# Hymba-style block on eight cores: the first tile's forget products by pairs of w_ada pieces, key evictions in another order, copies of w_in and the second gate's pieces taken in the first stage

## The chip, the cores and the metric

The kernel runs on the 8 cores of one Trainium2 chip. Each core takes 4 of the 32 sequences, 8192 tokens, and runs the same program; no core waits for another. The metric is the device time in microseconds (us) of the slowest core, as the median of runs.

## The reference, cut to what matters

```python
c_act = silu(c)                                    # (B, 1024)
mod = c_act @ w_ada + b_ada                        # (B, 6*1024)
sh_a, sc_a, gt_a, sh_m, sc_m, gt_m = split(mod, 6)
u = rmsnorm(h, norm_mix_w) * (1 + sc_a) + sh_a
q, f_logit, v, g, p = split(u @ w_in, [512, 1024, 1536, 2048])
o_rec = hgrn2(q, f_logit, v, g, lbs, g_norm_w)     # gated linear recurrence, 4 heads, chunks of 32
o_pool = pool_mixer(p, w_pool, pool_scale)         # trailing means over 2, 4, 8, 16 tokens, then a map
h = h + gt_a * (concat(o_rec, o_pool) @ w_out)
u = rmsnorm(h, norm_mlp_w) * (1 + sc_m) + sh_m
h = h + gt_m * (square(relu(u @ w_up)) @ w_down)
out = rmsnorm(h)
```

All of mod depends on c alone. Its scale and shift of the first sub-layer (sc_a, sh_a) are needed before anything can be projected, its gates (gt_a, gt_m) only when a sub-layer's output is added.

## The kernel before, in words

A core works on 16 tiles of 512 tokens. In steady state the turn of tile t holds the MLP of tile t and the token mixing of tile t+1: TensorE's program writes out by hand how up products (`up_`), down products (`down_`), the projections f, q, g, p (feature-major, `chunk`: 8 matmuls of 128x512) and v (`tok_`), the recurrence (`scores`, `key_tr`, `state_`, `head_out`, `mean_sq`) and the output products (`out_`) follow each other. Tile 0's token mixing and the first part of tile 1's stand ahead of that loop, in a first stage written out by itself. Each engine has one program in fixed order; they meet by semaphores, one for each kind of event, counted by the class `Tally`.

Weights come in pieces of 128 x 2048 bf16, 512 KB in the core's memory. `pieces` lists them in the order of use, `place` gives each its slot: eight slots (`wsl`) used in turn, and in the first stage some more in tiles that are not yet in use. In the first tiles GpSimd's queue loads a piece from its float32 original and converts it on the way (`cast_`, L1739); SyncE's queue copies it back to a bf16 scratch in device memory (`keep`, L1814), and later tiles are loaded from there (`load_`, L1825). A load into a slot waits until the slot's last reader is done (`release`) and, if that piece was to be copied out, until the copy has landed (`kept_l`). w_in is copied out in tile 0, w_out in tile 1, w_up and w_down half in tile 1 and half in tile 2.

w_ada comes in 24 pieces of 256 columns (`ada_`, L1721). Pieces 0 to 3 are sh_a, 4 to 7 sc_a, 8 to 11 gt_a, 12 to 19 sh_m and sc_m, 20 to 23 gt_m. `mod_cols` multiplies a piece with c (16 matmuls of 4 columns, L334); `mod_add` and `mod_A` on VectorE make the modulation of it, and `mod_even` on ScalarE (L1002) and `mod_` on VectorE (L1224) apply it to the transposed rows, half of the eight row blocks each. `mod_gate0` makes the first gate from pieces 8 to 11 in the first stage. The last four pieces go through the ring as pieces of the kind "gate", between w_up's and w_down's of tile 0, and `mod_gate1` (L359) and `gate_add1` make the second gate there.

The first stage in TensorE's order: `mod_cols` 0 and 1, the transposes of tile 0 (L386), `mod_cols` 2 to 7, then f, q, v, p and g of tile 0, and between p and g the scores and key transposes of the four heads; then the 16 states. In GpSimd's order: the rows of tile 0, pieces 0 to 7 of w_ada, the ten pieces of w_in, the rows of tile 1, w_out. SyncE loads the small tensors, waits for the sixth `mod_cols`, loads the first gate's bias as a broadcast to 128 partitions (512 KB, L1805), waits for the first gate, then for `mod_cols` 19, and only then copies out w_in. ScalarE evicts the key transposes (`ev_key`, L916), makes SiLU of g (L881) and the sums of squares and reciprocal roots for tile 1's norm (`sumsq` L974, `rstd` L980 and L983), and copies each state to bf16 (`Sbf_`, L922), which the state update after the next (L1345) waits for.

Of the kernel before, what the change touches and what calls it, by code (L numbers as in the profile page):

```python
# [87 lines left out]
def build_nc():  # L88
# [34 lines left out]
    with ExitStack() as st:  # L123
# [133 lines left out]
        for t in range(NT):  # L257
# [19 lines left out]
        def store_tile(kind, pc):  # L277
            return {"win": 0, "wout": 1, "gate": 0}.get(kind, 1 + pc % 2)
# [4 lines left out]
        def stored(p):  # L283
            return p[0] != "gate" and p[1] == store_tile(p[0], p[2])
# [16 lines left out]
        def ada_at(i):  # L301

            return i if i < 8 else (0, 1, 2, 8, 9, 10, 11, 12, 0, 1, 2, 12)[i - 8]
# [16 lines left out]
        def tensor_program(e):  # L320
# [33 lines left out]
            def mod_gate1(half):  # L354
                w.wait_ge(hid_a, hid_a[0, 28 + half])
                for part in range(2):
                    n = piece("gate", 0, 2 * half + part)
                    for k in range(8):
                        m = e.matmul(V(pb[half], part * 256, [[1, 256]], n=4), lhsT=V(cact, k * 4, [[1, 4]]), rhs=W8(n, k, 0, 256),  # L359
                                     start=k == 0, stop=k == 7, skip_group_check=True)  # L360
                    m.then_inc(adap.mark("g", half, part), 1)
                    release[n] = (adap, ("g", half, part))
# [27 lines left out]
            def chunk(n, off, srcT, bank):  # L390
                for k in range(8):
                    i = e.matmul(pb[bank][:], lhsT=W8(n, k, off, 128), rhs=row(srcT, k), start=k == 0, stop=k == 7)  # L392
                return i

# [41 lines left out]
            def tok_(t, which, j):  # L436
# [6 lines left out]
                elif which == ("p" if t == 1 else "v") and j < 2 or (t, which) == (1, "v") and j >= 2:  # L443
                    w.wait_ge(silu_a, silu_a["g", t, j])
# [181 lines left out]
            def down_(t, hf, kq, j):  # L626
                n = piece("wdn", t, 8 * hf + kq)
                if kq == 0:
                    if hf == 0:
                        w.wait_ge(hid_a, hid_a[t, 28 + j])  # L630
                        if t == 0 and j < 2:
                            w.wait_ge(gate_d, gate_d[1, j])
# [4 lines left out]
                last = 1 if (t, hf, kq) == (0, 0, 0) else 3  # L637
                if j == last or kq == 7:
                    i.then_inc(downp.mark(t, hf, kq, j), 1)
                if j == last:  # L640
                    release[n] = (downp, (t, hf, kq, j))

            def down_all(t, hf, kq):
                for j in (2, 3, 0, 1) if (t, hf, kq) == (0, 0, 0) else range(4):
# [8 lines left out]
            mod_cols(0, 0)  # L653
            mod_cols(1, 0)
            w.wait_ge(small_l["idn"], 16)
            norm_tr(1, 0)
            for i in range(2, 8):
                mod_cols(i, 0)
            for h in range(4):
                f_(0, h)  # L660
# [70 lines left out]
            for j in range(4):  # L731
                tok_(1, "p", j)

            for t in range(NT):
# [84 lines left out]
                if t == 0:  # L819
# [1179 lines left out]
```

## Time and profile before

| | us |
|---|---|
| median of 3 runs | 2827.67 (2827.1 to 2958.67) |
| profiled execution, its own time | 2840.96 |
| its span on the slowest core (core 4) | 2839.4 |
| spans of the 8 cores | 2812.1 to 2839.4 |
| TensorE busy on core 4 | 2728.9 (96%) |
| VectorE, ScalarE, GpSimd busy | 1569.2, 1469.7, 452.2 |

The profile is of one execution. Times in it count from the first instruction of the core named. Busy TensorE is not TensorE at its peak: the clock that the chip grants it, as a share of 2.4 GHz, stands beside the busy time in the views by stretches. An idle time is put down to what came last; idle time of an engine that nobody waits for costs nothing.

### The profile page before, as it was taken

To read this page: it belongs to the slowest core of one execution; us is meant where nothing else is said; L and a number is where in the kernel's file an instruction comes from. 1 tells how busy PE (TensorE), PEld (TensorE's weight loads), DVE (VectorE), ACT (ScalarE), POOL (GpSimd) and SP (SyncE) were. 2 spreads that over 40 slices of the span, in tenths; PEclk is the share of its full clock that TensorE was granted. 3 is DMA by queue.
4 is the path that set the end of the run, shared out by engine and by line. 5 is a ranking of instruction groups with operands and counts; after the bars stand their busy time and mean duration, and the time that the engine had idled before them with its cause. 6 is when DMAs were issued, how large, how long until landed. Compare 5 with 4: busy or idle time off the path is not lost.

```text
span 2839.4 us, 46959 instructions; the slowest of 8 cores (2812.1 to 2839.4 us)
## 1 busy us (share of the span) xinstructions
PE 2728.9 (96%) x15632; PEld 1322.9 (47%) x15632; DVE 1569.2 (55%) x3090; ACT 1469.7 (52%) x2577; POOL 452.2 (16%) x564
## 2 busy tenths in 40 slices
PE   4699899999999999999999999999999999999998
PEld 2354354454544445454444545444454544445443
DVE  3646455465665646566564656556465655656522
ACT  4645265473654637465463746546374554627341
POOL 2201014021110303011030301203030120303000
PEclk9788999999999999999999999999999999999999
DMA  9868889988656667564766757476565657666553
GB/s 176 144 134 146 182 191 231 216 220 250 218 181 214 211 181 242 159 230 169 213 215 178 249 153 232 169 221 206 179 234 172 217 183 228 201 178 215 158 181 107
DMA packets 267667, 552.64 MB, mean 195 GB/s; under 512 B 140444, under 2 KB 140700, under 8 KB 267432
## 3 DMA queue, kind: packets, MB, share of 16 engines
q1 hardware_dynamic: 223368, 390.52, 44.2%
q0 software_dynamic: 44064, 159.11, 23.4%
q8 instruction: 132, 2.16, 0.3%
q14 instruction: 103, 0.84, 0.1%
HBM read 525.63 MB, written 57.70 MB: 205 GB/s over the span
## 4 chain that ended last, share of the span: by engine, by line
PE 87%; DMA 6%; issue 3%; ACT 2%; DVE 2%; POOL 0%; ACTq 0%; DVEq 0%; SPq 0%; another core or an unknown queue 0%; POOLq 0%
PE pb L392 43%; PE pb L636 28%; PE pb L609 8%; PE pb L457 4%; DMA wsl<-w_down 3%; DMA hidT<-w_ada 1%; DMA wsl<-w_out 1%; PE pb L516 1%; PE pb L535 1%; ACT pb L943 1%; DMA wsl<-wout_s 1%; DMA wsl<-w_up 1%; PE pb L531 0%; PE pb L476 0%; PE pb L386 0%
## 5 line engine op out<-in xcount | busy, mean ns | idle before, releaser
L392 PE MATMUL pb<-u2T,wsl 128*128 128x512 bf16 x4192 | 958.3, 383 | 5.0 <-ACT u2T L1002 4.0
L636 PE MATMUL pb<-wsl,hidT 128*128 128x512 bf16 x4096 | 900.0, 380 | 9.7 <-DMA wsl<-w_down 9.1
L392 PEld LDWEIGHTS pb<-u2T,wsl 128*128 128x128 bf16 x4192 | 405.1, 98 | 482.0 <-issue 43.6
L636 PEld LDWEIGHTS pb<-wsl,hidT 128*128 128x128 bf16 x4096 | 397.9, 98 | 490.4 <-issue 24.2
L947 ACT ACTIVATE hidT<-pb 128x512 bf16<-128x512 f32 x512 | 302.0, 596 | 257.0 <-DVE pb L1223 232.3
L392 PE MATMUL pb<-ucT,wsl 128*128 128x512 bf16 x1888 | 428.4, 382 | 2.7 <-ACT vtok L911 2.7
L1219 DVE TENSOR_TENSOR pb<-pb,gbc 128x512 f32<-128x512 f32 x256 | 177.3, 697 | 377.9 <-PE pb L636 305.5
L1345 DVE SCALAR_TENSOR_TENSOR S<-S,decs,pb 128x128 f32<-128x128 f32 x1024 | 287.0, 343 | 59.0 <-PE pb L516 31.9
L1223 DVE TENSOR_SCALAR pb<-pb 128x512 f32<-128x512 f32 x256 | 178.0, 696 | 225.6 <-PE pb L392 225.5
L392 PEld LDWEIGHTS pb<-ucT,wsl 128*128 128x128 bf16 x1888 | 183.7, 98 | 217.8 <-issue 14.6
L1711 POOL DMA_DIRECT2D out<-xh x60 | 32.4, 542 | 1325.1 <-DVE xh L1421 1323.1
L922 ACT ACTIVATE Sbf<-S 128x512 bf16<-128x512 f32 x256 | 160.5, 628 | 132.6 <-DVE S L1345 130.1
L974 ACT ACTIVATE Et<-xh 128x1024 bf16<-128x1024 f32 x60 | 62.8, 1047 | 306.5 <-DVE xh L1219 306.4
L609 PE MATMUL pb<-wsl,ucT 128*128 128x512 bf16 x960 | 212.9, 383 | 8.2 <-DMA wsl<-w_out 8.0
L943 ACT ACTIVATE pb<-pb 128x512 f32<-128x512 f32 x256 | 151.0, 590 | 30.5 <-PE pb L392 30.4
L974 ACT ACTIVATE xn<-xh 128x1024 bf16<-128x1024 f32 x72 | 76.0, 1055 | 172.0 <-DVE xh L1219 172.0
L1219 DVE TENSOR_TENSOR xh<-xh,pb 128x512 f32<-128x512 f32 x256 | 163.7, 679 | 0.8
L1219 DVE TENSOR_TENSOR rsb<-pb,rsb 128x512 f32<-128x512 f32 x64 | 44.2, 691 | 196.4 <-ACT rsb L934 196.4
L609 PEld LDWEIGHTS pb<-wsl,ucT 128*128 128x128 bf16 x960 | 94.5, 99 | 124.1 <-issue 13.0
L457 PE MATMUL pb<-wsl,ucT 128*128 128x256 bf16 x960 | 111.1, 275 | 0.2 <-DVE vtok L1274 0.2
L1236 DVE TENSOR_TENSOR_SCAN xn<-scanm_t,ta 128x512 f32<-128x512 bf16 x62 | 74.0, 1214 | 62.8 <-ACT ta L890 62.8
L457 PEld LDWEIGHTS pb<-wsl,ucT 128*128 128x128 bf16 x960 | 94.2, 99 | 18.6 <-issue 0.7
(184 smaller groups left out, 2420.1 us busy)
## 6 DMA issues: line engine op xcount, KB each, us to landing
wsl<-wup_s SPq DMA_DIRECT2D x216, 512.0 KB, 5.5
wsl<-wdn_s SPq DMA_DIRECT2D x216, 512.0 KB, 4.6
wsl<-win_s SPq DMA_DIRECT2D x140, 512.0 KB, 4.9
xh<-x POOLq DMA_DIRECT2D x64, 512.0 KB, 7.2
out<-xh POOLq DMA_DIRECT2D x60, 512.0 KB, 6.5
wsl<-wout_s SPq DMA_DIRECT2D x56, 512.0 KB, 3.9
wsl<-w_up POOLq DMA_DIRECT2D x40, 512.0 KB, 12.3
wsl<-w_down POOLq DMA_DIRECT2D x40, 512.0 KB, 15.1
```

The source lines that it names most:

```text
L392: i = e.matmul(pb[bank][:], lhsT=W8(n, k, off, 128), rhs=row(srcT, k), start=k == 0, stop=k == 7)
L457: i = e.matmul(V(pb[tok_bank(t, which, j)], half * 256, [[1, 256]]), lhsT=V(uc(t), k * TT + j * 128, [[1, 128]]), rhs=W8(n[half], k, 0, 25 ...
L609: i = e.matmul(pb[bank][:], lhsT=V(uc(t), k * TT + j * 128, [[1, 128]]), rhs=W4(n, k % 4), start=k == 4, stop=k == 3)
L636: i = e.matmul(pb[j][:], lhsT=V(hidT, k * TT + j * 128, [[1, 128]]), rhs=W4(n, k % 4), start=k == 0, stop=k == 31)
L922: e.activation(out=row(Sbf, (16 * t + c + 1) % 5), in_=row(S32, (c + 1) % 2), func=AF.Copy).then_inc(Sbf_a.mark(t, c), 1)
L943: e.activation(out=pb[m % 4][:], in_=pb[m % 4][:], func=AF.Relu).then_inc(relu_a.mark(t, m), 1)
L947: e.activation(out=row(hidT, m), in_=pb[m % 4][:], func=AF.Square).then_inc(hid_a.mark(t, m), 1)
L974: e.activation(out=dump, in_=rows, func=AF.Square, accum_out=V(ss, r * 4 + j % 2, [[1, 1]])).then_inc(norm_a.mark("s", which, t, j), 1)
L1219: return e.tensor_tensor(out=o, in0=a, in1=b, op=op)
L1223: return e.tensor_scalar(out=o, in0=a, scalar1=s1, scalar2=None, op0=o0)
L1236: e.tensor_tensor_scan(out=bb_(t, h, 0, [[1, TT]]), data0=scanm[:], data1=ta_(t, h), initial=0.0, op0=ALU.mult, op1=ALU.add).then_inc(head ...
L1345: i = e.scalar_tensor_tensor(out=V(S32, (c + 1) % 2 * TT + h * 128, [[1, 128]]), in0=V(S32, c % 2 * TT + h * 128, [[1, 128]]), scalar=V(de ...
```

## The change

It has four parts.

1. Tile 0's start. w_ada's pieces are loaded in the order 0, 4, 1, 5, then two pieces of w_in (2 and 3, the forget columns of heads 0 to 3), then 2, 6, 3, 7. For each pair p (piece p of the shift, 4 + p of the scale) `mod_cols` runs, the new `mod_first(p)` on VectorE makes two row blocks' modulation and for odd p applies it, ScalarE applies it for even p, and the new `f_first(p)` on TensorE adds those two row blocks' share to the forget products of heads 0, 1 and 2. Head 3's follow as before. The results of `mod_cols` go to bank 3 in place of 0. The broadcast of the first gate's bias waits for the second g product in place of the sixth `mod_cols`.
2. ScalarE: the first two sums of squares of tile 1, their reciprocal roots and the third key eviction stand ahead of the four SiLUs of g.
3. The second gate: pieces 20 to 23 are loaded like the others of w_ada, into places that pieces 16 to 19 leave, and multiplied between and behind the pooling products of tile 1 into banks 6 and 7. Tile 1's third and fourth v products wait for the two additions. The kind "gate" leaves the ring.
4. SyncE copies w_in's pieces out once tile 1's second forget product is done, ahead of the first gate's row and the second gate's bias.

```diff
-                pieces += U + [("gate", 0, i) for i in range(4)]
+                pieces += U
...
-            return i if i < 8 else (0, 1, 2, 8, 9, 10, 11, 12, 0, 1, 2, 12)[i - 8]
+            return i if i < 8 else (0, 1, 2, 8, 9, 10, 11, 12, 0, 1, 2, 12, 0, 1, 2, 3)[i - 8]
...
+            def mod_gate1(i):
+
+                r, half, off = ada_at(i), (i - 20) // 2, i % 2 * 256
+                w.wait_ge(ada_l[r], ada_l[r][i])
+                w.wait_ge(silu_a, silu_a["g", 1, 2 + half])
+                for k in range(8):
+                    m = e.matmul(V(pb[6 + half], off, [[1, 256]], n=4), lhsT=V(cact, k * 4, [[1, 4]]),
+                                 rhs=ada_view(i, k * 256, [[1, 256]]), start=k == 0, stop=k == 7, skip_group_check=True)
+                m.then_inc(adap.mark(i), 1)
...
+            def f_first(p):
+
+                if p % 2 == 0:
+                    w.wait_ge(mod_a, mod_a[1, 0, 2 * p + 1])
+                else:
+                    w.wait_ge(mod_d, mod_d[1, 0, 2 * p + 1])
+                for h in range(3):
+                    n = piece("win", 0, 2 + h // 2)
+                    for k in (2 * p, 2 * p + 1):
+                        i = e.matmul(pb[f_bank(0, h)][:], lhsT=W8(n, k, (h % 2) * 128, 128), rhs=row(uc(0), k), start=k == 0, stop=k == 7,
+                                     skip_group_check=True)
...
+                    if (t, which) == (1, "v"):
+                        w.wait_ge(gate_d, gate_d[1, j - 2])
...
+            for p in range(1, 4):
+                w.wait_ge(set_d, set_d["m0", p - 1])
+                mod_cols(p, 3)
+                mod_cols(4 + p, 3)
+                f_first(p - 1)
+            f_first(3)
+            f_(0, 3)
...
-                if t == 0:
-                    mod_gate1(0)
-                    mod_gate1(1)
...
+            def mod_first(p):
+
+                both = [[32, 2], [4, 2], [1, 4]]
+                w.wait_ge(adap, adap[4 + p])
+                tt_(V(modT, p * 8, both), V(pb[3], p * 8, both), V(bada, p * 2, [[8, 2], [1, 2], [0, 4]]), ALU.add).then_inc(
+                    set_d.mark("m0", p), 1)
+                w.wait_ge(set_d, set_d["m0", p])
+                Ap = V(A1, p * 8, [[4, 2], [1, 4]])
+                ts_(Ap, V(modT, 32 + p * 8, [[4, 2], [1, 4]]), 1.0, None, ALU.add, None).then_inc(set_d.mark("A1", p, 0), 1)
+                w.wait_ge(set_d, set_d["A1", p, 0])
+                tt_(Ap, Ap, V(nmw, p * 2, [[1, 2], [0, 4]]), ALU.mult).then_inc(set_d.mark("A1", p), 1)
...
             decays(1, 0)
             ev_tok(1, "p", 3)
+            gate_add1(0)
             decays(1, 1)
+            gate_add1(1)
...
-                    w.wait_ge(adap, adap[i - 8 if i < 19 else 15])
+                    w.wait_ge(adap, adap[15 if i == 19 else i - 8 if i < 20 else min(i - 4, 18)])
+                if i == 23:
+                    w.wait_ge(outp, outp[0, 3, 1])
...
-            w.wait_ge(adap, adap[5])
+            w.wait_ge(proj, proj["g", 0, 1])
             small("bgb", gbc[0][:], bgate_d.ap()[0, 0:1, :].broadcast_to([128, D]))
+            w.wait_ge(proj, proj["f", 1, 1])
+            for n in range(first):
+                if pieces[n][0] == "win":
+                    keep(n)
```

TensorE's order at the start, from the first `mod_cols` to tile 0's v products (L334 is `mod_cols`, L386 a transpose, L392 a product by `chunk`, L404 of the changed program `f_first`, L457 and L474 v). Before:

```order
L334 MATMUL pb<-cact,hidT 128x4 x32
L386 MATMUL pb<-cbt,xn 128x128 x32
L334 MATMUL pb<-cact,hidT 128x4 x96
L392 MATMUL pb<-u2T,wsl 128x512 x64
L457 MATMUL pb<-wsl,u2T 128x256 x64
```

The same place of the changed program:

```order
L334 MATMUL pb<-cact,hidT 128x4 x32
L386 MATMUL pb<-cbt,xn 128x128 x32
L334 MATMUL pb<-cact,hidT 128x4 x32
L404 MATMUL pb<-u2T,wsl 128x512 x6
L334 MATMUL pb<-cact,hidT 128x4 x32
L404 MATMUL pb<-u2T,wsl 128x512 x6
L334 MATMUL pb<-cact,hidT 128x4 x32
L404 MATMUL pb<-u2T,wsl 128x512 x12
L392 MATMUL pb<-u2T,wsl 128x512 x40
L474 MATMUL pb<-wsl,u2T 128x256 x64
```

24 of the 64 products of f and q have moved between the small ones, 12 of them ahead of the last pair of pieces.

ScalarE's order between the second key eviction and the first state copy (koutk is the evicted key, sg SiLU of g, L974 and L994 a sum of squares with L980, L983 and L1000, L1003 behind it, L1048 and L1068 a small copy). Before:

```order
L916 ACTIVATE koutk<-pb 128x512
L881 ACTIVATE sg<-pb 128x512 x4
L974 ACTIVATE xn,ss<-xh 128x1024
L916 ACTIVATE koutk<-pb 128x512
L974 ACTIVATE xn,ss<-xh 128x1024
L980 ACTIVATE rst<-ss,epsc 128x2
L983 ACTIVATE rst<-rst 128x2
L916 ACTIVATE koutk<-pb 128x512
L974 ACTIVATE xn,ss<-xh 128x1024 x2
L980 ACTIVATE rst<-ss,epsc 128x2
L983 ACTIVATE rst<-rst 128x2
L1048 ACTIVATE qtil<-pb 128x512
```

The same place of the changed program:

```order
L936 ACTIVATE koutk<-pb 128x512
L994 ACTIVATE xn,ss<-xh 128x1024 x2
L1000 ACTIVATE rst<-ss,epsc 128x2
L1003 ACTIVATE rst<-rst 128x2
L936 ACTIVATE koutk<-pb 128x512
L901 ACTIVATE sg<-pb 128x512 x4
L936 ACTIVATE koutk<-pb 128x512
L994 ACTIVATE xn,ss<-xh 128x1024 x2
L1000 ACTIVATE rst<-ss,epsc 128x2
L1003 ACTIVATE rst<-rst 128x2
L1068 ACTIVATE qtil<-pb 128x512
```

The fourth key eviction follows the SiLUs at once; two sums of squares have moved ahead of them.

SyncE's order behind the small tensors (gbc<-b_gate 128x1024 is the first gate's bias, 4x1024 the second's; win_s is w_in's scratch). Before:

```order
L1805 DMA gbc<-b_gate 128x1024
L1883 DMA gate_s<-Et 4x1024
L1805 DMA gbc<-b_gate 4x1024
L1814 DMA win_s<-wsl 128x2048 x6
L1814 DMA win_s<-hidT 128x2048 x2
L1814 DMA win_s<-wsl 128x2048 x2
L1867 DMA gate_s<-gbc 4x1024
```

The same place of the changed program:

```order
L1846 DMA gbc<-b_gate 128x1024
L1855 DMA win_s<-wsl 128x2048 x6
L1855 DMA win_s<-hidT 128x2048 x2
L1855 DMA win_s<-wsl 128x2048 x2
L1928 DMA gate_s<-Et 4x1024
L1846 DMA gbc<-b_gate 4x1024
L1908 DMA gate_s<-gbc 4x1024
```

The ten copies stand ahead of the two gates' rows.

## Rows read from the trace of the kernel before

**Rows 1.** The page: span; in 40 slices of 71 us TensorE's clock and GB/s

```profile
span 2839.4 us, 46959 instructions; the slowest of 8 cores (2812.1 to 2839.4 us)
...
PEclk9788999999999999999999999999999999999999
...
GB/s 176 144 134 146 182 191 231 216 220 250 218 181 214 211 181 242 159 230 169 213 215 178 249 153 232 169 221 206 179 234 172 217 183 228 201 178 215 158 181 107
```

**Rows 2.** TensorE's waits, 0 to 700 us, core 4: in total, times, longest

```profile
PE pb L636 <- DMA wsl<-w_down: 9.1, 3, 5.1
PE pb L609 <- DMA wsl<-w_out: 8.0, 1, 8.0
```

**Rows 3.** Order of time, TensorE, core 4: start us, us, what, [idle before, releaser]

```profile
18.00 0.56 PE L334 MATMUL pb<-cact,hidT 128*128 128x4 bf16 x16 [18.00 <-DMA hidT<-w_ada]
...
41.91 0.57 PE L334 MATMUL pb<-cact,hidT 128*128 128x4 bf16 x16 [4.53 <-DMA hidT<-w_ada]
46.47 15.55 PE L392 MATMUL pb<-u2T,wsl 128*128 128x512 bf16 x64 [3.99 <-ACT u2T L1002]
63.06 7.15 PE L457 MATMUL pb<-wsl,u2T 128*128 128x256 bf16 x64 [1.03 <-DMA wsl<-w_in]
```

**Rows 4.** DMA issues of three short stretches, near 34, 12 and 46 us

```profile
gbc<-b_gate SPq DMA_DIRECT2D x1, 512.0 KB, 10.9
...
wsl<-w_in POOLq DMA_DIRECT2D x1, 512.0 KB, 51.2
...
xh<-x POOLq DMA_DIRECT2D x3, 512.0 KB, 35.0
```

**Rows 5.** Order of time, ScalarE, core 4

```profile
78.50 0.58 ACT L916 ACTIVATE koutk<-pb 128x512 bf16<-128x512 bf16 x1
...
85.45 0.60 ACT L881 ACTIVATE sg<-pb 128x512 bf16<-128x512 f32 x1 [1.13 <-PE pb L392]
85.95 1.05 ACT L974 ACTIVATE xn<-xh 128x1024 bf16<-128x1024 f32 x1
...
88.69 1.28 ACT L980 ACT_TABLE_LOAD   x1
...
90.48 0.58 ACT L916 ACTIVATE koutk<-pb 128x512 bf16<-128x512 bf16 x1
...
94.20 1.14 ACT L922 ACTIVATE Sbf<-S 128x512 bf16<-128x512 f32 x2
```

**Rows 6.** TensorE in order of time, core 4: tile 1, pooling and output products

```profile
188.28 2.26 PE L392 MATMUL pb<-ucT,hidT 128*128 128x512 bf16 x8 [0.71 <-DVE pT L1274]
...
310.03 14.29 PE L609 MATMUL pb<-wsl,ucT 128*128 128x512 bf16 x52 [7.98 <-DMA wsl<-w_out]
```

**Rows 7.** Order of time, GpSimd's DMA issues, core 4

```profile
173.63 0.80 POOL L1739 DMA_DIRECT2D wsl<-w_up  x1 [17.04 <-DMA win_s<-wsl]
...
200.59 0.53 POOL L1739 DMA_DIRECT2D wsl<-w_up  x1 [20.17 <-DMA win_s<-wsl]
```

**Rows 8.** Stretches, core 4: us, busy PE, PEld, DVE, ACT, POOL, clock, DMA, GB/s

```profile
150.00:175.00 25.00, 24.16 (x211) 11.83 (x209) 11.79 (x21) 11.01 (x20) 1.41 (x3) 0.81 0.29 87
175.00:200.00 25.00, 24.29 (x130) 12.41 (x129) 14.66 (x25) 16.33 (x28) 1.50 (x3) 0.81 1.02 224
```

**Rows 9.** The same view: four stretches of core 4, two of core 6

```profile
132.00:164.00 32.00, 32.00 (x209) 15.39 (x208) 12.90 (x22) 10.33 (x18) 1.06 (x2) 0.81 0.23 39
...
288.00:290.00 2.00, 2.00 (x27) 1.16 (x24) 0.00 (x0) 0.73 (x2) 0.00 (x0) 0.92 1.03 221
...
310.00:316.00 6.00, 5.97 (x15) 2.14 (x16) 2.47 (x4) 1.15 (x2) 0.00 (x0) 0.50 0.95 193
...
330.00:440.00 110.00, 106.92 (x624) 54.30 (x624) 57.88 (x101) 64.77 (x111) 14.69 (x27) 1.00 0.89 186
...
132.00:164.00 32.00, 31.27 (x238) 16.45 (x242) 15.02 (x27) 14.36 (x25) 1.05 (x2) 1.00 0.26 46
286.00:290.00 4.00, 0.00 (x0) 0.00 (x0) 0.00 (x0) 0.00 (x0) 0.00 (x0) 0.58 1.03 388
```

More of the change, by code:

```diff
@@ L277, in store_tile @@
         def store_tile(kind, pc):
-            return {"win": 0, "wout": 1, "gate": 0}.get(kind, 1 + pc % 2)
+            return {"win": 0, "wout": 1}.get(kind, 1 + pc % 2)
         def casted(p):
@@ L283, in stored @@
         def stored(p):
-            return p[0] != "gate" and p[1] == store_tile(p[0], p[2])
+            return p[1] == store_tile(p[0], p[2])
         def w_view(n, off, dims):
@@ L352, in mod_gate0 @@
                 m.then_inc(adap.mark(i), 1)
[L354 to L362, printed above, removed]
+            def mod_gate1(i):
[6 more added lines that the diff above has]
+                m.then_inc(adap.mark(i), 1)
             def norm_tr(which, t, kps=range(4)):
@@ L650, in down_end @@
                         down_(t, hf, kq, j)
-            mod_cols(0, 0)
-            mod_cols(1, 0)
+            mod_cols(0, 3)
+            mod_cols(4, 3)
             w.wait_ge(small_l["idn"], 16)
             norm_tr(1, 0)
[L657 to L660, printed above, removed]
+            for p in range(1, 4):
[5 more added lines that the diff above has]
+            f_(0, 3)
             for h in range(4):
@@ L730, in tensor_program @@
             g_(1, 1)
-            for j in range(4):
-                tok_(1, "p", j)
+            tok_(1, "p", 0)
+            tok_(1, "p", 1)
+            mod_gate1(20)
+            mod_gate1(21)
+            tok_(1, "p", 2)
+            tok_(1, "p", 3)
+            mod_gate1(22)
+            mod_gate1(23)
             for t in range(NT):
@@ L1468, in vector_program @@
                 scale_(1, 0, j)
-            mod_add(0, 16, 0, "m0", 7)
-            mod_A("A1", A1, nmw, 8, "m0")
-            mod_(1, 0)
+            for p in range(4):
+                mod_first(p)
             for h in range(4):
@@ L1749, in pool_program @@
             small("idn", V(cbt, 0, [[1, 128]]), cb_d.ap()[:, 0:128])
-            for i in range(8):
+            for i in (0, 4, 1, 5):
                 ada_(i)
             casts(0, 2)
+            for i in (2, 6, 3, 7):
+                ada_(i)
             small("scanm", scanm[:], scan_d.ap())
@@ L1768, in pool_program @@
                                 scalar2=None, op0=ALU.mult).then_inc(xn_p.mark(j), 1)
-            for i in range(16, 20):
+            for i in range(16, 24):
                 ada_(i)
@@ L1885, in sync_program @@
             small("bg1", V(gbc[1], 0, [[1, D]], n=4), bgate_d.ap()[1])
-            for n in range(first):
-                if pieces[n][0] == "win":
-                    keep(n)
+            gate_keep1()
             u0 = number["wup", 0, 0]
```

47 lines of the change are left out of this document (23 added, 24 removed).

## The prediction

> **What bounds the kernel now.** I read the page first, then the list of who waited for whom on TensorE, and then the order of time around each long wait. The page says that the slowest core, core 4, spans 2839.4 us [rows 1]; the program took 2840.96 us in that execution, 1.6 us more than the span. The three unprofiled runs have a median of 2827.67 us, so the profiled one stands 13.3 us above it. I make the sum against the profiled time and subtract it from the median. TensorE is busy nearly all the time after the first 130 us. What the change can win lies in the waits of the start-up and of the first two tiles.
>
> In the first 700 us TensorE waits 8.0 us for one w_out piece and 9.1 us in three parts for w_down pieces [rows 2]. Ahead of that stand the waits of the start-up, for w_ada, for w_in and for ScalarE's evictions. The change aims at the start and at w_out, and perhaps reaches a part of w_down.
>
> The page's clock row has its second to fourth slices below full clock [rows 1], that is from 71 to 284 us, though TensorE is busy there. That matters below.
>
> **Part 1, the start.** The last w_ada piece of the first eight lets TensorE run at 41.91 us, the forget products start at 46.47 and are followed by q without a break, 64 matmuls in 15.55 us (243 ns each). Then v waits 1.03 us, until 63.06, for a w_in piece [rows 3]. That piece was issued near 12 us and needed 51.2 us to land [rows 4]: the queues, not the engines, time the start. Two edits touch this.
>
> First, the broadcast of the first gate's bias. SyncE issued it at 34 us and it took 10.9 us beside the weights [rows 4]. It moves behind the second g product, near 78 us. Its 512 KB at the 176 GB/s of the first slice [rows 1] are 3.0 us, and every w_in piece behind it can land that much earlier, v's at about 60.1. Its own consumer, the gate addition, stands behind the first states, whose copy starts at 94.20 us [rows 5].
>
> Second, the pairs. Two w_in pieces now come ahead of the last four w_ada pieces. The first w_ada piece was there at 18.0 us and the eighth at 41.9 [rows 3], so a piece takes 3.4 us, bias broadcast included. The last w_ada piece thus lands near 41.9 + 2 x 3.4 - 3.0 = 45.7. Behind it stand 0.6 us of small matmuls, three small VectorE operations and two modulations, some 2.1 us in all. Of the 64 matmuls of f and q only 46 are left then. 45.7 + 0.6 + 2.1 + 46 x 0.243 = 59.6 us, just ahead of v's weights at 60.1. So the pairs do not win time of their own. They keep TensorE from being late now that w_ada comes later, and v's weights still end the wait. If the scattered f matmuls find TensorE at the lower clock, or the broadcast's time is not given back, v starts between 60.1 and 63.1. The term is 0 to 3.0 us; I take 2.3, near the upper end, as the transfer is really gone.
>
> **Part 2, the key evictions.** ScalarE finished the key tile of head 1 at 79.1, waited for g, and ran the fourth SiLU of g at 85.45. Only then came two squares, a table load of 1.28 us, and in between the third and fourth key tile, the fourth at 90.48. Then two more squares, and the first state copy at 94.20 [rows 5]. TensorE's state products waited for the fourth key tile. Now two squares, the small ln and exp, and the third key tile go into ScalarE's gap ahead of g. Counting from 79.1: two squares 2.5, ln and exp 0.8 to 82.5, key tile 83.0, table load 84.3, four SiLUs (the last not before 85.45) to about 86.4, fourth key tile to 87.0. State products then start 4.1 us earlier. They cannot keep all of it, since the third state update waits for the first state copy. ScalarE still has two squares (2.3), a table load with ln and exp (2.0) and one copy (0.5) between the key tile and it, so that copy comes at 91.6 in place of 94.20. The gain is 2.6 us. The condition is that the next tile's rows are there: they were issued near 46 us and took 35 us [rows 4], 79 to 81 us, less the 3 us from part 1. If they are 2 us late the gain is 0.6; if the states could use the whole lead it is 4.1. I take 2.6.
>
> **Part 3, the second gate's pieces.** Four pieces of w_ada with 32 matmuls leave tile 0's turn from up to down products, and stand between tile 1's pooling products. 32 matmuls go, 32 come: no gain by count. But TensorE waited 0.71 us for VectorE's eviction among the pooling products [rows 6], and 16 of these matmuls now stand there and hide it: 0.7 us. Two additions on VectorE come into the stretch ahead of v's third product, which waits for them; on ScalarE a pass of this size takes 0.6 us [rows 5], so with both some 1.5 us, as an estimate. Three up products and two of v, over 8 us on TensorE, stand between and cover them; without that cover 1.5 us are lost. On GpSimd's queue the four loads come ahead of the first w_up piece. The last three wait for the last small matmuls and the last output product of tile 0. These end ahead of 173.63 us, where w_up's first load went out in the old order [rows 7], and the four need 12 us at 3.0 each. The first two are wanted one product ahead of 188.28 us [rows 6], the others two products behind it, so I take no wait.
>
> **Part 4, the copies of w_in and the traffic.** SyncE issued the copies of w_in only when the small matmuls of tile 0 had ended. GpSimd's first w_up load waited 17.04 us for them, until 173.63, and the fifth 20.17 us more, until 200.59 [rows 7]. The DMA engines stood at a share of 0.29 from 150 to 175 us and at 1.02 from 175 to 200 [rows 8]. Then came w_out's wait: 7.98 us to 310.03, and the matmuls behind it ran 52 in 14.29 us, 275 ns each in place of 216 (512 columns at 2.4 GHz are 213), since the clock had fallen to 0.50 (the 1.2 GHz level) in the pause and stayed there to 316 us [rows 6, 9]. Now the ten copies, 5.2 MB, go out behind tile 1's second forget product, near 125 us, and the four w_ada loads, 2.1 MB, between 150 and 167 us. At the 224 GB/s of the full stretch [rows 8] that is 33 us of transfers moved out of it, and the fifth w_up load, which then waits only for its slot, goes out up to 20 us earlier. Against a wait of 8.0 us that is four times enough. The four gate pieces also leave the ring of eight weight slots. I take the whole wait, 8.0 us, and the slow restart, 52 x 59 ns = 3.0 us. The lower bound is 0, if another queue or slot order holds w_out back; the upper adds 2.0, half of the 4.0 that w_down's two shorter waits cost [rows 2]. I leave that out, since most of w_down's wait belongs to tile 1, where the weights are both cast and copied out, and which the change does not relieve.
>
> **The sum.** 2.3 + 2.6 + 0.7 + 8.0 + 3.0 = 16.6 us. 2841.0 - 16.6 = 2824.4 us for an execution like the profiled one, and 2827.7 - 16.6 = 2811 us for the median. By the lower values of parts 1 and 2 it is 2815, by the upper ones with w_down's share 2807.
>
> **The rivals.** *The clock stays down (slower).* Core 4 ran at 0.81 from 132 us at the latest, rose between 288 and 290 us while TensorE was busy the whole time, and has 1.00 in the long stretch behind its own pause [rows 9]. Just then core 6, of the same die, stood idle, in its own wait for w_out [rows 9]. So the pause that the change removes may be what ends the lower clock. If nothing pauses, 0.81 lasts to the next common wait, near 440 us. TensorE was busy 107 us of the 110 from 330 to 440 [rows 9], about 129 us of 290 to 440; each costs 1/0.81 - 1 = 0.235 more, 30 us. With the gain of 16.6 that is 2827.7 - 16.6 + 30 = 2841 us. It decides as soon as the hold lasts 70 us longer. For it speaks the coincidence; against it, that the cores run dense at 1.00 for the following 2300 us, so load alone does not bring 0.81, and the end may be a matter of time only.
> The Trainium skill (TensorE: Matmul & The Clock Gate, Part 1) tells of a peak-current limit that puts a whole die at 13/16 clock under dense matmuls and holds it while the load lasts. By that rule this rival would be the forecast; the trace agrees on the value 0.81, but not on the whole die: core 6 kept 1.00 from 132 to 164 us while core 4 had 0.81 [rows 9].
>
> *The w_out wait stays.* If w_out's pieces are held by their place in GpSimd's queue and by slots, parts 1 to 3 remain: 5.6 us, 2822 us. The DMA share of 1.02 and the 33 us against 8 speak against it.
>
> *The change does not do what it says at the start.* v's weights land no earlier, or the states do not follow: 2827.7 - 11.7 = 2816 us.
>
> **How the numbers follow.** The forecast has 0.60 with its own range of 2805 to 2818, the clock rival 0.20, the w_out wait 0.10, the start 0.10. The range is 2800 to 2844: it takes in all four and some us for what the rows don't show below. A difference of 2%, 57 us, is about what a measurement of this kernel can tell from no change. No case reaches it, except a clock that stays at 0.81 for 250 us more than that rival says, 0.03. Faster by over 2% needs more than all waits named here, 0.01. Within 2%: 0.96.
>
> **What would show it.** In the changed profile: v's first product near 60 to 61 us; the first state products near 84 us (4 us from part 2, 3 from part 1); no wait of over 0.4 us at the pooling products of tile 1; copies of w_in from about 125 us and a DMA share well over 0.29 up to 155; the first w_up load near 165; no wait for w_out near 290; and every core that falls to 0.81 back at 1.00 before 300 us. A clock of 0.81 beyond 330 us with no w_out wait would make the clock rival right; a w_out wait of over 4 us would make part 4 wrong.

## The result

The changed kernel takes 2807.19 us, the median of four runs (2805.56 to 2807.56), against 2827.39 us of the kernel before in the same measurement. The ratio of the undisturbed executions is 0.9932, with a 95% interval of 0.992 to 0.9944. That is 20.2 us less, where 16.6 were forecast, and 2807 against a predicted 2811. The profiled execution took 2805.56 us by its own time. All medians below leave out the executions in which one die ran slow as a whole (the slowest of before took 3326.75 us, with the four cores of one die at a mean clock of 0.81 to 0.82).

The page of the changed kernel, with its span and TensorE's clock and GB/s in 40 slices of 70 us; compare [rows 1]:

```profile
span 2804.0 us, 46986 instructions; the slowest of 8 cores (2795.4 to 2804.0 us)
...
PEclk9799999999999999999999999999999999999999
...
GB/s 172 196 159 190 166 196 233 189 280 207 240 168 223 178 213 209 177 229 170 216 181 240 211 166 225 174 228 185 199 237 173 226 172 215 202 180 217 158 180 106
```

The spans lie within 9 us of each other. Of before they lay 27 us apart. The third and fourth slices stand at 9 where [rows 1] has 8. In stretches of 10 us from 50 to 460 us no core of this profile stays at 0.81.

TensorE's waits from 0 to 700 us, core 3 (in total, times, longest); compare [rows 2]:

```profile
PE pb L533 <- DVE S L1365: 11.1, 3, 6.8
PE pb L651 <- DMA wsl<-w_down: 7.5, 3, 4.0
```

The wait for w_out is gone, on all eight cores. w_down's is 7.5 us here and 9.1 on core 4 before, but over the eight cores it is 3.6 to 8.9 us, 6.6 in the mean, against 3.8 to 9.3 and 6.2 before: it did not fall. At the scan's start L533 waits for VectorE for 11.1 us; the same wait was 9.7 us before.

TensorE in order of time at the start; compare [rows 3]:

```profile
47.14 0.56 PE L334 MATMUL pb<-cact,hidT 128*128 128x4 bf16 x16 [2.92 <-DMA hidT<-w_ada]
47.56 4.16 PE L404 MATMUL pb<-u2T,wsl 128*128 128x512 bf16 x12
51.56 8.80 PE L392 MATMUL pb<-u2T,wsl 128*128 128x512 bf16 x40
60.20 7.15 PE L474 MATMUL pb<-wsl,u2T 128*128 128x256 bf16 x64
```

The eighth piece of w_ada lets TensorE go on at 47.14 and not at 41.91, and v still starts at 60.20 and not at 63.06. Its row has no bracket: v's weights are there. On this core, and on six of the others, what ends last is now the eighth w_ada piece, with 52 of the 64 f and q products behind it; core 1 still waits 0.56 us for its w_in piece.

ScalarE in order of time; compare [rows 5]:

```profile
79.14 0.60 ACT L936 ACTIVATE koutk<-pb 128x512 bf16<-128x512 bf16 x1 [0.16 <-PE pb L513]
79.76 1.28 ACT L901 ACT_TABLE_LOAD   x1
81.05 2.14 ACT L901 ACTIVATE sg<-pb 128x512 bf16<-128x512 f32 x4
83.09 0.59 ACT L936 ACTIVATE koutk<-pb 128x512 bf16<-128x512 bf16 x1
...
88.10 1.14 ACT L942 ACTIVATE Sbf<-S 128x512 bf16<-128x512 f32 x2
```

The fourth key tile is evicted at 83.09 and not at 90.48, the first state copy stands at 88.10 and not at 94.20.

GpSimd's DMA issues in order of time; compare [rows 7]:

```profile
156.95 1.59 POOL L1760 DMA_DIRECT2D hidT<-w_ada  x3 [10.11 <-PE pb L334]
158.51 2.16 POOL L1778 DMA_DIRECT2D wsl<-w_up  x4
...
252.74 0.53 POOL L1778 DMA_DIRECT2D wsl<-w_out  x1 [3.55 <-PE pb L392]
253.25 1.06 POOL L1693 DMA_DIRECT2D fg<-x  x2
254.29 1.07 POOL L1693 DMA_DIRECT2D qs<-x  x2
256.41 0.53 POOL L1778 DMA_DIRECT2D wsl<-w_out  x1 [1.04 <-PE pb L651]
```

The first w_up loads go out at 158.51 and not at 173.63, and wait for no copy. SyncE's own order, with the ten copies at 123 to 131 us:

```profile
123.29 5.97 SPq L1855 DMA_DIRECT2D win_s<-wsl  x6
129.36 1.65 SPq L1855 DMA_DIRECT2D win_s<-hidT  x2
131.10 0.85 SPq L1855 DMA_DIRECT2D win_s<-wsl  x2
```

Stretches of core 3 (us, busy PE, PEld, DVE, ACT, POOL, clock, DMA share, GB/s); compare [rows 8, 9]:

```profile
132.00:164.00 32.00, 29.66 (x256) 15.59 (x255) 14.39 (x25) 12.81 (x24) 4.75 (x9) 0.98 0.80 197
240.00:290.00 50.00, 49.03 (x289) 22.73 (x288) 29.37 (x64) 22.26 (x40) 8.78 (x17) 1.00 0.76 168
```

The DMA share from 132 to 164 us is 0.80 and not 0.23. From 240 to 290 us, where half of before's cores were at 0.81 and the others came to their wait for w_out, TensorE is busy for 49 of 50 us at full clock.

### The profile page after: what moved, and what is told of

Same layout as the page of the kernel before. It is cut to its first block, busy times and chain, and to the rows that moved or that the text cites. A ratio compares the mean times of both kernels' runs of the same rounds, so it can differ in the third digit from the quotient of the medians.

```text
span 2804.0 us, 46986 instructions; the slowest of 8 cores (2795.4 to 2804.0 us)
## 1 busy us (share of the span) xinstructions
PE 2705.6 (96%) x15632; PEld 1316.2 (47%) x15632; DVE 1570.4 (56%) x3099; ACT 1469.0 (52%) x2577; POOL 452.3 (16%) x564
## 4 chain that ended last, share of the span: by engine, by line
PE 87%; DMA 4%; ACT 3%; issue 3%; DVE 2%; POOL 0%; ACTq 0%; DVEq 0%; POOLq 0%
PE pb L392 42%; PE pb L651 29%; PE pb L626 8%; PE pb L474 4%; DMA wsl<-w_down 3%; DMA hidT<-w_ada 1%; PE pb L533 1%; PE pb L552 1%; ACT pb L963 1%; PE pb L548 1%; DVE rsb L1239 0%; ACT rsb L952 0%; PE pb L493 0%; PE pb L386 0%; ACT rsb L954 0%
## 5 line engine op out<-in xcount | busy, mean ns | idle before, releaser
L392 PE MATMUL pb<-u2T,wsl 128*128 128x512 bf16 x4168 | 939.8, 379 | 1.7 <-ACT hidT L967 1.6
L651 PEld LDWEIGHTS pb<-wsl,hidT 128*128 128x128 bf16 x4096 | 398.2, 98 | 489.4 <-issue 20.2
L392 PEld LDWEIGHTS pb<-u2T,wsl 128*128 128x128 bf16 x4168 | 399.4, 98 | 466.8 <-issue 3.4
L392 PE MATMUL pb<-ucT,wsl 128*128 128x512 bf16 x1888 | 424.6, 379 | 2.7 <-ACT vtok L931 2.7
L392 PEld LDWEIGHTS pb<-ucT,wsl 128*128 128x128 bf16 x1888 | 182.8, 98 | 215.1 <-issue 2.9
L994 ACT ACTIVATE Et<-xh 128x1024 bf16<-128x1024 f32 x60 | 62.8, 1047 | 315.1 <-DVE xh L1239 315.1
L994 ACT ACTIVATE xn<-xh 128x1024 bf16<-128x1024 f32 x72 | 76.0, 1056 | 161.0 <-DVE xh L1239 161.0
L474 PE MATMUL pb<-wsl,ucT 128*128 128x256 bf16 x960 | 109.5, 273 | 0.0
L474 PEld LDWEIGHTS pb<-wsl,ucT 128*128 128x128 bf16 x960 | 93.6, 98 | 17.4
```

Of the source, the lines that this page charges most:

```text
L474: i = e.matmul(V(pb[tok_bank(t, which, j)], half * 256, [[1, 256]]), lhsT=V(uc(t), k * TT + j * 128, [[1, 128]]), rhs=W8(n[half], k, 0, 25 ...
L651: i = e.matmul(pb[j][:], lhsT=V(hidT, k * TT + j * 128, [[1, 128]]), rhs=W4(n, k % 4), start=k == 0, stop=k == 31)
L994: e.activation(out=dump, in_=rows, func=AF.Square, accum_out=V(ss, r * 4 + j % 2, [[1, 1]])).then_inc(norm_a.mark("s", which, t, j), 1)
```

## The experiments

Each comparison shares its runs of the kernel before. In the table, "before" is the median of those, "left" the difference, and the ratio has its 95% interval.

| kernel | us | before | left | ratio |
|---|---|---|---|---|
| c_after (the change) | 2812.5 | 2834.6 | -22.1 | 0.9926 (0.991 to 0.9942) |
| u_bias | 2815.3 | 2834.6 | -19.3 | 0.9944 (0.9921 to 0.9967) |
| u_keys | 2816.1 | 2834.6 | -18.4 | 0.9937 (0.9921 to 0.9953) |
| u_copies | 2817.0 | 2834.6 | -17.6 | 0.9943 (0.9925 to 0.9961) |
| u_pairs | 2811.6 | 2833.3 | -21.6 | 0.9926 (0.9912 to 0.994) |
| o_copies | 2832.5 | 2833.3 | -0.8 | 0.9996 (0.9986 to 1.0007) |
| o_gate | 2823.4 | 2833.3 | -9.9 | 0.9965 (0.9953 to 0.9978) |
| o_gate_copies | 2818.9 | 2833.3 | -14.4 | 0.9951 (0.9936 to 0.9966) |
| p_xrows | 2836.1 | 2842.0 | -5.9 | 0.9971 (0.9935 to 1.0008) |
| x_states | 2804.6 | 2842.0 | -37.5 | 0.9847 (0.9778 to 0.9916) |
| x_states_nopairs | 2803.9 | 2842.0 | -38.1 | 0.9846 (0.9792 to 0.99) |
| c_after2 (the change) | 2812.3 | 2834.7 | -22.4 | 0.9921 (0.9908 to 0.9934) |

The first eight ran on one chip, in two measurements with their own runs of before, the next three on a second, where the kernel before behaved otherwise (below), the last on a third. The two rows of x_states do not measure their edit, as said there.

### One part undone

u_bias puts the broadcast of the first gate's bias back to its early place:

```diff
-            w.wait_ge(proj, proj["g", 0, 1])
+            w.wait_ge(adap, adap[5])
             small("bgb", gbc[0][:], bgate_d.ap()[0, 0:1, :].broadcast_to([128, D]))
```

> The changed kernel with the first gate's bias broadcast back behind the fourth-last small matmuls (beside the weights of the start). Theory: its 512 KB delay everything behind by 3.0 us at 176 GB/s, so v's first product starts near 63 us in place of 60.2 and the kernel takes 2 to 3 us more than the changed one, 2810 us. Rival (the start is bound by the chain of the last pair, not by transfers): under 1 us more.

u_keys gives ScalarE its old order at the key evictions:

```diff
+            for h in range(4):
+                silu_(0, "g", h)
             sumsq(1, 1, 0)
+            ev_key(0, 2)
             sumsq(1, 1, 1)
             rstd(1, 1, 0)
-            ev_key(0, 2)
-            for h in range(4):
-                silu_(0, "g", h)
             ev_key(0, 3)
```

> The changed kernel with ScalarE's old order of key evictions. Theory: the first state copy ends the wait, so 2.6 us more than the changed kernel, 2810 us, with the fourth key tile 4.1 us later. Rival (the states use the whole lead of the key tile): 4 us or more, 2811 to 2812 us.

u_pairs leaves out f_first and mod_first: w_ada's eight pieces in order ahead of w_in, then modulation and the forget products as before, with the broadcast still late:

```diff
...
-            for i in (0, 4, 1, 5):
+            for i in range(8):
                 ada_(i)
             casts(0, 2)
-            for i in (2, 6, 3, 7):
-                ada_(i)
...
```

> The changed kernel without the pairs: w_ada's pieces 0 to 7 first, one modulation of all eight, then the forget products; the bias broadcast stays late. Theory (v's weights end the wait either way): the same time as the changed kernel within 1 us, v's first product between 60 and 61 us. Rival (the pairs carry the gain of the start): v's first product near 62 us or later and 2 us or more lost.

u_copies moves the ten copies back behind the second gate's bias:

```diff
-            w.wait_ge(proj, proj["f", 1, 1])
-            for n in range(first):
-                if pieces[n][0] == "win":
-                    keep(n)
...
             small("bg1", V(gbc[1], 0, [[1, D]], n=4), bgate_d.ap()[1])
+            for n in range(first):
+                if pieces[n][0] == "win":
+                    keep(n)
```

> The changed kernel with w_in's copies back behind the second gate's bias; the second gate's pieces stay in the first stage and out of the ring. Traffic theory: of the 33 us of moved transfers 23 come back and 10 stay away, which is as much as the old wait for w_out; the wait for w_out comes back with 0 to 4 us, 2807 to 2812 us. Rival (w_up's slots are held by the copies, and that alone made the wait): the wait is back whole, 8 to 10 us and 2 to 3 us of slow restart, 2817 to 2820 us.

And c_after is the changed kernel unedited, the base of these four:

> The changed kernel again, as the base for the three kernels beside it. Traffic theory and clock theory both: 2805 to 2809 us, 18 to 22 us under the kernel before. Clock theory (a part of the gain is that the changed kernel avoids the 0.81 clock that four cores had before): no core shows 0.81 between 120 and 290 us here, while the kernel before shows it again. If 0.81 shows up here in some core, the clock has nothing to do with the change.

c_after takes 2812.5 us, over the 2805 to 2809 expected, but the kernel before is slower on this chip too, and the difference of 22.1 us is at the upper end of the 18 to 22 expected. The clock theory failed in its half on the kernel before: in the 22 executions of before kept in the two measurements on this chip no core has a mean clock under 0.984 (the four slow cores of the first profile had 0.976 to 0.981). So the gain does not need the 0.81. u_copies takes 4.5 us more than c_after, a time in the range of its rival, but neither theory has the wait: w_out's is back on two cores only, with 3.7 and 3.3 us, and TensorE waits for w_up instead, for 2.4 to 7.7 us.

I read four marks off TensorE's order of time and took the mean over the 8 cores (each number is a mean of 8 start times, for u_bias of 6, as explained below the table): v's first product, the first and the second group of state products (L533), and the first gate product.

| kernel | v | states 1 | states 2 | gate |
|---|---|---|---|---|
| before | 62.86 | 91.00 | 97.28 | 119.50 |
| the change, first profile | 60.29 | 83.97 | 91.47 | 113.31 |
| c_after | 61.70 | 85.38 | 92.89 | 114.73 |
| u_bias, its six cores at full clock | 64.28 | 87.96 | 95.46 | 117.31 |
| u_keys | 62.06 | 90.21 | 96.49 | 118.33 |
| u_pairs | 61.50 | 85.19 | 92.68 | 114.90 |

In the profile of u_bias cores 2 and 3 were at 0.81 from 57 us on. Their 64 v products take 8.58 us and not 7.15, and they reach the first state products 28.4 us behind v, the other six 23.7 us, as all cores of c_after do. The table takes the six.

Rows are to be compared within one chip: the changed kernel itself starts v at 60.29 in the first profile and at 61.70 in c_after. The bias's place is worth 2.6 us at all four marks, and 2.8 us of the whole time, as its theory had it. The key order is worth 4.8 us at the first state products, of which 3.6 are left at the second and at the gate products, and 3.6 of the time; that is between the theory's 2.6 and the rival's 4. Together they give 6.2 us at the gate products, as the first profiles do (119.50 - 113.31). The pairs are worth nothing that can be told from noise, 0.2 us at v and at the gate products, with opposite signs: without them (core 4 of u_pairs) the eighth w_ada piece lets TensorE run at 41.10 us and not at 46.89 as in c_after, but then 4.0 us go to the modulations and all 64 products of f and q stand behind it in place of 52. What comes earlier by the one goes by the other, and v follows without a wait in both.

In u_keys the wait that the old order makes is plain, on TensorE, core 4 in order of time:

```profile
90.51 0.61 PE L533 MATMUL pb<-vtok,koutk 32*128 32x128 bf16 x16 [5.40 <-ACT koutk L936]
91.06 0.61 PE L585 MATMUL pb<-cbt,wpool_t 128*128 128x128 bf16 x4
96.79 0.61 PE L533 MATMUL pb<-vtok,koutk 32*128 32x128 bf16 x16 [5.12 <-DVE S L1365]
```

### The second gate and the copies, alone and together

These three start from the kernel before. o_copies takes part 4 of the change alone, the copies behind tile 1's second forget product. o_gate takes part 3 alone (w_ada's pieces 20 to 23 outside the ring, `mod_gate1` between the pooling products). o_gate_copies takes both.

The edit of o_copies:

```diff
+            w.wait_ge(proj, proj["f", 1, 1])
+            for n in range(first):
+                if pieces[n][0] == "win":
+                    keep(n)
             w.wait_ge(gate_d, gate_d[0, 1])
...
             small("bg1", V(gbc[1], 0, [[1, D]], n=4), bgate_d.ap()[1])
-            for n in range(first):
-                if pieces[n][0] == "win":
-                    keep(n)
```

> The kernel before with w_in's copies taken early and nothing else. Traffic theory: 23 us of transfers leave the full stretch, the 8 to 10 us of w_out's wait and the slow restart go, 11 us under the kernel before, 2816 us. Rival (the four gate pieces in the ring hold w_out back): at most 4 us under it, w_out's wait stays with 5 us or more.

> The kernel before with the second gate's pieces in the first stage and nothing else. Traffic theory: 10 us of transfers leave the full stretch, w_out's wait shrinks to under 4 us, 7 to 12 us under the kernel before. Rival (the copies alone made the wait): w_out's wait stays with 6 us or more, 1 to 3 us under the kernel before.

> The kernel before with both, the copies early and the second gate in the first stage; start and key evictions as before. Theory: 12 us under the kernel before, 2815 us, no more than the better of the two edits by itself and 1 us, since both remove the same wait. Rival (each removes its own wait): as much as the two together, near 20 us.

The copies alone are worth 0.8 us, within the error, though they did what they should: in o_copies they stand at 130 to 139 us, and no cast of w_up waits for them. The wait for w_out stayed, with 9.8 to 12.1 us over the eight cores. TensorE's waits of core 4:

```profile
PE pb L609 <- DMA wsl<-w_out: 9.9, 1, 9.9
```

The gate move alone takes 9.9 us away, and shortens that wait to 0.5 us on core 4 (2.4 at most on the others); it leaves a wait of 6.4 us for w_up. The same wait is 7.7 us in u_copies. The early copies remove it, so they are worth 4.5 us, but only beside the gate move. Both together give 14.4 us, more than 9.9 + 0.8: neither the 12 us of the theory nor the 20 of its rival.

Why the gate pieces held w_out back can be read in GpSimd's order of time of o_copies, core 4. Up to 255.98 us a cast goes out each 3.5 to 4.5 us, as up products release slots:

```profile
255.98 0.53 POOL L1739 DMA_DIRECT2D wsl<-w_out  x1 [3.55 <-PE pb L392]
257.16 0.53 POOL L1739 DMA_DIRECT2D wsl<-w_out  x1 [0.65 <-PE pb L359]
258.03 0.53 POOL L1739 DMA_DIRECT2D wsl<-w_down  x1 [0.34 <-issue]
258.91 0.53 POOL L1739 DMA_DIRECT2D wsl<-w_down  x1 [0.35 <-issue]
259.78 0.53 POOL L1739 DMA_DIRECT2D wsl<-w_out  x1 [0.35 <-issue]
260.30 1.06 POOL L1656 DMA_DIRECT2D fg<-x  x2
261.33 1.07 POOL L1656 DMA_DIRECT2D qs<-x  x2
263.34 0.53 POOL L1739 DMA_DIRECT2D wsl<-w_out  x1 [0.93 <-PE pb L636]
```

The four gate pieces keep four of the eight slots until the second gate's products run. Those are 32 matmuls, and give the four slots back within 4 us. So four casts and the four rows of x of tile 2 go out in a burst, and the w_out piece that TensorE wants next stands behind them. It was issued at 263.34 and TensorE went on at 292.26, after 28.9 us. In the changed kernel the same piece goes out at 256.41, behind casts 3.5 to 4.7 us apart, and nobody waits for it. The four rows of x stand just ahead of it there too, so they alone do not make the wait; they do it behind the burst of casts.

p_xrows tests this by itself. It is the kernel before, and only this piece moves ahead of the four rows of x:

```diff
+                if t == 0:
+                    casts(mid + 8, mid + 9)
                 if t + 2 < NT:
                     for j in range(4):
                         xc_(t + 2, j)
...
-                casts(mid + 8, hi)
+                casts(mid + 9 if t == 0 else mid + 8, hi)
```

> The kernel before with one reordering: for tile 0's stage, GpSimd issues the second piece of w_out's third pair ahead of the four rows of x of tile 2 and not behind them; nothing of the change under study is in it. Theory of the burst (w_out's piece is late because it is the ninth of nine transfers issued within 8 us of the moment at which the four gate pieces give their slots back): TensorE's wait for w_out near 300 us falls from 8 to 10 us to under 3 us, and the time is 8 to 11 us under before, a ratio of 0.996 to 0.997, as much as o_gate gave. Rival (the piece waits for a slot of the ring or for traffic of the whole stretch, not for its place in the queue): the wait stays over 6 us and the time is within 2 us of before.

The wait for w_out is gone on seven cores, and 2.2 us are left on core 0. Another of 5.3 us, for w_down, stands in its place on core 1, TensorE's waits from 120 to 340 us:

```profile
PE pb L636 <- DMA wsl<-w_down: 5.3, 2, 2.7
PE pb L386 <- DVE A L1223: 2.3, 1, 2.3
```

The interval of the ratio reaches 1.0008, since on this chip most executions of both kernels had pairs of cores at a lower mean clock: the time of the slowest core shows no gain clear of noise. Over the cores with a mean clock of 0.984 or more the spans can be compared: 44 of p_xrows have a median of 2813.6 us, 50 of before 2820.9, that is 7.3 us. The theory had 8 to 11 and the rival under 2, nearer to the theory. So the wait hangs on the place in the queue, and by the spans, a comparison chosen after the run, that is most of what the gate move won (9.9).

### The state copies

x_states asks what is late next at the start. In the changed kernel ScalarE's first two state copies move ahead of the reciprocal root and the copy of the map:

```diff
+            Sbf_(0, 0)
+            Sbf_(0, 1)
             rstd(1, 1, 1)
...
-            for c in range(4):
+            for c in range(2, 4):
                 Sbf_(0, c)
```

> The changed kernel, with ScalarE's first two copies of the scan's state ahead of the reciprocal root of the second tile and the copy of the map. Theory (after the key evictions the first gate products wait for the chain of state copies, and that chain starts with its first copy): the first state copy ends near 85.8 us and not 88.1, the first gate product comes 1.3 to 2.3 us earlier than 113.2, and the time is 1 to 2 us under c_after's, a ratio to before of 0.992. Rival (the later state copies wait for VectorE's copies of the decayed states anyway): the first gate product stays within 0.5 us of 113.2 and the time within 0.7 us of c_after's.

> The same reordering of ScalarE's state copies in the changed kernel without the products by pairs (u_pairs). Theory (the pairs are worth nothing, whether or not the start of the scan is earlier): the same time as x_states within 1.5 us. Rival (the pairs give their 1 to 2 us once something behind them in the first stage is shorter): 1 to 3 us above x_states.

From the first state products to the first gate product it takes 28.2 us (means over 8 cores: 83.49 to 111.65), and in c_after 29.4 (85.38 to 114.73). The chain is 1.2 us shorter: short of the theory's 1.3 to 2.3, over its rival's 0.5. The chips differ, but this stretch is 29.3 to 29.4 us on every core of c_after, c_after2 and the first profile. The time does not settle it. On this chip the kernel before had the lower clock in all but one of its eight executions, so the ratio of 0.985 is not the edit's. Against that one, 2825.71 us, x_states gives 0.9925, and c_after gave 0.9926 on its chip. The pairs are again worth nothing in the time, 2803.9 without and 2804.6 with them, though at v and at the first gate product the profile without them is 0.5 and 0.9 us later (60.30 and 112.52 against 59.81 and 111.65).

> The changed kernel again, unedited, beside the kernel before. In the last runs executions of the kernel before and of p_xrows had pairs of cores at the granted clock 0.98 in the mean and a time of 2833 to 2862 us, and none of x_states and x_states_nopairs had. Theory A (the changed start of the scan or the shorter first stage keeps pairs of cores off the 0.81): where the kernel before has such pairs, the changed kernel has none, its times lie within 3 us of 2805 to 2810, and the ratio is under 0.990. Theory B (the pairs come by chance, or it was the reordered state copies that kept them away): the changed kernel shows such pairs as often as the kernel before. Where neither kernel has such pairs on this chip, both give a ratio of 0.992 to 0.994 and the question stays open. Beside x_states, if the runs of before have the same times: 1 to 2 us more than its 2804.6 by the theory of the state copies, under 0.7 us by its rival.

On the third chip neither kernel had such pairs in any execution, and the ratio of 0.9921 repeats c_after's. The two theories on them stay undecided.

## Why the prediction was right, and which of its steps was not

*The start.* Forecast was v near 60 to 61 us: it starts at 60.20. The term for the bias and the pairs was 2.3, the measured 2.8 in the time and 2.6 at v. The split was right too: the bias gives all, the pairs nothing. One step was not: v's weights do not end the wait. They are there on seven of eight cores, and the eighth w_ada piece with the 52 products behind it (the prediction counted 46) sets the start of v. By the prediction's own terms 52 products would give 61.0 us. On the profiled core they start right behind the small matmuls, since the first six of them belong to the pair before and cover the modulations priced at 2.1 us, and the 52 take 12.6 us; the piece came at 47.14 and not at 45.7. These misses cancel, which is luck.

*The key evictions.* The step that not all of the lead is kept was right, and its term was too small: 4.8 us at the first state products and 3.6 kept, where 4.1 and 2.6 were forecast. The sum had the fourth key tile evicted at 87.0 us, 84.2 with the bias's 2.8 taken off; it ends at 83.68. The four SiLUs take the 2.1 us forecast; the two squares with ln and exp take 2.8 us from the end of the second key tile and not 3.3. And it had 4.8 us of steps between that and the first state copy, where the rows show 4.4 (83.68 to 88.10). That is 0.9 of the 1.0 us. Its own addition slips by 0.2 us: 87.0 + 4.8 is 91.8 and not 91.6.

*The second gate's pieces.* The step that failed is this one: "32 matmuls go, 32 come: no gain by count", with 0.7 us for all of it. The pieces are no cost on TensorE, but they were four slots of the ring, and alone their move took 9.9 us away. The prediction named the four slots in a half sentence of part 4 and priced nothing by them.

*The copies and w_out's wait.* The size was nearly right, the reason was not. The sum put 8.0 + 3.0 us on the copies, by "33 us of transfers moved out of" the full stretch. o_copies moved those of the copies and gained 0.8 us, with the wait at 9.9. So traffic over a long stretch did not end last; a burst of eight transfers just ahead of the piece did. With traffic as the reason, the rival "the w_out wait stays" was argued against with the wrong row: the piece was indeed held by slots and by its place in the queue, but the change frees those too. The 14.4 us of both together are the 11.7 of the sum (0.7 + 8.0 + 3.0) and 2.7 more. The sum's waits were read on core 4, at 0.81 of the clock until 288 us. On the four cores of the same profile at full clock w_out's wait is 6.5 to 10.3 us, 9.1 in the mean, and the one at the pooling products 1.3 and not 0.7; in o_copies, all at full clock, w_out's is 10.9 in the mean. That could make up most of the 2.7; it was not tried by itself. Why the copies give 4.5 us beside the gate move, because slots come free earlier (GpSimd's w_up loads waited for the copies in [rows 7]) or because traffic moves, was not separated.

*The rest.* No wait stands at tile 1's pooling products, and v's third product does not wait for the additions, as forecast. Leaving w_down out of the sum was right: over the eight cores its waits did not fall (6.2 us before, 6.6 behind). The parts add up: 14.4 + 3.6 + 2.8 = 20.8 us, against 22.1 measured on that chip and 20.2 in the first measurement.

*The profiled time.* The sum stood against an execution of 2841.0 us, 13.3 above the median. Four of its cores ran at 0.81 until 289 us, and none of the changed kernel's did. The four span 2829.3 to 2839.4 us and the other four at most 2821.3, 17.3 over the 2804.0 of the changed kernel. So the clock makes up most of what the profiles differ by (35 us) beyond the medians (20).

*The clock rival.* It did not come: in none of the three profiles of the changed kernel does a core stay at 0.81. Its mechanism was neither shown nor refuted. Its sums have two slips: an execution whose clock stays down was 13.3 us over the median before, so by its own terms it would take 2854 us and not 2841, and a further 250 us at 0.81 are more than the 2% need, some 190 us are enough. One execution of u_bias had the lower clock, with cores 2 and 3 at 0.81; stretches of core 2:

```profile
62.00:72.00 10.00, 10.00 (x66) 7.07 (x65) 9.69 (x14) 8.61 (x16) 0.00 (x0) 0.81 1.02 146
...
132.00:164.00 32.00, 31.05 (x224) 15.47 (x223) 14.05 (x26) 10.69 (x18) 1.58 (x3) 0.81 0.79 209
320.00:326.00 6.00, 6.00 (x25) 2.46 (x24) 3.93 (x7) 2.59 (x6) 3.40 (x6) 0.81 0.64 101
326.00:329.00 3.00, 2.17 (x34) 1.84 (x33) 1.35 (x2) 1.12 (x2) 0.81 (x1) 0.90 1.09 168
330.00:440.00 110.00, 108.12 (x621) 53.95 (x622) 59.42 (x103) 65.95 (x113) 15.36 (x28) 1.00 0.90 185
```

There the 0.81 came earlier, at 57 us, gave way to 0.50 in the waits from 100 to 128 us, and lasted to 326 us and not to 289, with no w_out pause at 289 on any core. That execution took 2843.1 us where the other eight have 2813 to 2818. The loss of 28 us is near the rival's 30, but from another stretch, as the rival had the 0.81 last to 440 us. And it ended while no core paused for more than 1.8 us between 320 and 330. In p_xrows, core 4, it ended at 289 without any wait of its own:

```profile
286.00:288.00 2.00, 2.00 (x27) 1.21 (x25) 0.00 (x0) 0.69 (x2) 0.07 (x1) 0.81 0.94 162
288.00:290.00 2.00, 2.00 (x10) 0.84 (x8) 0.56 (x1) 1.04 (x2) 0.00 (x0) 0.84 0.99 256
290.00:292.00 2.00, 2.00 (x11) 0.89 (x10) 0.83 (x2) 1.25 (x3) 0.53 (x1) 1.00 1.02 197
```

Core 0 of that execution did pause just ahead of it, for 2.2 us between 284 and 288. What ends the hold stays open.

## What to carry to other kernels

Work that takes no time on its engine can still hold slots: when many slots are released at once, the queue behind them issues in a burst, and the piece wanted next can land behind all of it. So read the issue order just ahead of a long DMA wait before blaming the traffic of the stretch, and try the reordering alone; here moving one piece took the wait away. A core at a lower clock can show a shorter wait than one at full clock (w_out's, before: 4.1 to 8.0 us against 6.5 to 10.3), so compare cores of equal clock, and look at all cores before you call a wait of one core shorter.

## What the runs showed of the hardware

The 0.81 clock need not take a whole die. In three profiles it took cores in pairs: 0, 1, 4 and 5 in the profile of before and all but 0 and 1 in p_xrows, from 131 us, 5 to 8 us after TensorE came to full clock; 2 and 3 in u_bias, already from 57 us, some 2 us after it. In the first two the same cores ran at 1.00 from 60 to 80 us. The other pair of the same die kept 1.00 under the same work. The Trainium skill (TensorE: Matmul & The Clock Gate, Part 1) has the 13/16 level and a hold over the whole die while the load lasts; these three traces agree on the level, and not on the die or on the end, since the load went on for over 2300 us at 1.00.

It also goes by chip and, on one chip, by kernel. By the mean clock of each core (under 0.983 for a pair whose die was otherwise undisturbed) 7 of 8 executions of before and 9 of 9 of p_xrows had such a pair on the second chip, and none of the four each of x_states and x_states_nopairs. On the other two chips of the experiments none of the 30 executions of before had one. An execution of before with such pairs took 15 to 37 us more than the one without, as much as the whole change or more. Whether the start that x_states and x_states_nopairs share keeps the clock up on that chip was not shown: the changed kernel itself did not run there, and one execution of u_bias, with most of that start, had the lower clock on another chip.
